# A gated recurrence: from a state per 64-token chunk to a state per pair of chunks

**Trace summary.** How to read it: one execution, slowest core, us unless ns; L and a number is a source line. 1 busy time by engine, 2 the same in 40 slices (tenths; PEclk the granted TensorE clock), 3 DMA queues, 4 the chain that set the end, 5 groups by cost and what they waited for, 6 DMA issues and landing times.

```text
span 1762.7 us, 38266 instructions; the slowest of 8 cores (1752.0 to 1762.7 us)
## 1 busy us (share of the span) xinstructions
PE 1736.4 (99%) x13987; PEld 1189.0 (67%) x13987; DVE 861.4 (49%) x1821; ACT 684.7 (39%) x1397; POOL 249.9 (14%) x475
## 2 busy tenths in 40 slices
PE   7999999999999999999999999999999999999998
PEld 4666666666676666676667666666666666666667
DVE  4667752222465646656656554674572223522225
ACT  6223331111266766676667622432241111311113
POOL 2111311111210100100100111111111111111100
PEclk9999999999999999999999999999999999999999
DMA  9955787557974661741742797678756656895632
GB/s 184 210 84 77 127 140 109 84 85 127 176 135 80 106 128 56 123 105 57 144 89 65 143 190 129 108 158 155 141 95 122 103 110 107 149 179 96 116 53 97
DMA packets 101461, 208.89 MB, mean 119 GB/s; under 512 B 12064, under 2 KB 40992, under 8 KB 100128
## 3 DMA queue, kind: packets, MB, share of 16 engines
q0 software_dynamic: 63936, 113.27, 46.1%
q1 hardware_dynamic: 37200, 93.14, 18.1%
q10 hardware_dynamic: 144, 0.03, 0.0%
HBM read 289.42 MB, written 74.22 MB: 206 GB/s over the span
## 4 chain that ended last, share of the span: by engine, by line
PE 96%; DVE 1%; issue 1%; ACT 1%; DMA 1%; DVEq 0%; ACTq 0%; POOLq 0%
PE ps L713 96%; DMA wr<-w_gu 0%; DVE fw L732 0%; DVE ht L736 0%; DVE xr L736 0%; DMA xr<-x_in 0%; PE ps L1438 0%; ACT fw L717 0%; DVE ar L732 0%; ACT xr L717 0%; DVE S L1472 0%; ACT fw L741 0%; DVE xr L726 0%; ACT xr L724 0%; ACT fw L719 0%
## 5 line engine op out<-in xcount | busy, mean ns | idle before, releaser
L713 PE MATMUL ps<-ht,wr 128*128 128x342 bf16 (+7 forms) x6912 | 1144.9, 313 | 2.7 <-DMA wr<-w_gu 1.0
L713 PEld LDWEIGHTS ps<-ht,wr 128*128 128x128 bf16 x6912 | 659.7, 98 | 340.0 <-issue 9.4
L713 PE MATMUL ps<-ar,wr 128*128 128x342 bf16 (+4 forms) x2784 | 407.2, 301 | 0.0
L717 ACT ACTIVATE fw<-ps 128x342 f32<-128x342 f32 (+3 forms) x406 | 193.2, 479 | 537.1 <-PE ps L713 536.6
L713 PEld LDWEIGHTS ps<-ar,wr 128*128 128x128 bf16 x2784 | 265.6, 98 | 119.9 <-issue 0.3
L732 DVE TENSOR_TENSOR ar<-ps,fw 128x342 bf16<-128x342 f32 (+3 forms) x222 | 122.9, 558 | 331.2 <-PE ps L713 321.7
L732 DVE TENSOR_TENSOR fw<-ps,fw 128x342 f32<-128x342 f32 (+2 forms) x276 | 140.3, 513 | 152.4 <-PE ps L713 138.7
L713 PE MATMUL ps<-wr,ht 128*128 128x128 bf16 (+1 forms) x2080 | 200.5, 221 | 0.6 <-DVE ar L732 0.5
L741 ACT ACTIVATE fw<-xr 128x342 f32<-128x342 f32 (+6 forms) x177 | 82.1, 475 | 268.7 <-DVE xr L736 226.6
L713 PEld LDWEIGHTS ps<-wr,ht 128*128 128x128 bf16 (+1 forms) x2080 | 155.4, 114 | 26.8 <-issue 4.0
L753 POOL DMA_DIRECT2D wr<-w_gu x176 | 93.1, 531 | 463.3 <-PE ps L713 425.5
(11 more groups left out here) (123 smaller groups left out, 918.5 us busy)
## 6 DMA issues: line engine op xcount, KB each, us to landing
wr<-w_gu POOLq DMA_DIRECT2D x176, 256.0 KB, 6.3
wr<-w_mg POOLq DMA_DIRECT2D x64, 256.0 KB, 6.4
wr<-w_dn POOLq DMA_DIRECT2D x60, 256.0 KB, 4.7
wr<-w_qkv POOLq DMA_DIRECT2D x36, 256.0 KB, 10.3
wr<-w_dn POOLq DMA_DIRECT2D x30, 192.0 KB, 4.4
xd_scratch<-xr SPq DMA_DIRECT2D x32, 171.0 KB, 7.2
xr<-xd_scratch SPq DMA_DIRECT2D x16, 342.0 KB, 9.3
y_out<-xr SPq DMA_DIRECT2D x16, 342.0 KB, 6.8
```

What stands on the lines that cost most here:

```text
L713: P.op(PE, lambda e: e.matmul(o(), lhsT=l(), rhs=r(), start=start, stop=stop, skip_group_check=True), reads=rd, writes=wr)
L717: P.op(ACT, lambda e: e.activation(out=o(), in_=i(), func=func, scale=scale), reads=rd, writes=wr, lead=lead)
```

**Old kernel.**

| what | us |
|---|---|
| median of 3 runs | 1761.65 |
| lowest and highest | 1760.58, 1764.44 |
| profiled execution, its own time | 1764.44 |
| its span (slowest core) | 1762.7 |
| TensorE busy | 1736.4 (99%) |
| VectorE busy | 861.4 (49%) |
| ScalarE busy | 684.7 (39%) |
| GpSimd busy | 249.9 (14%) |

**Reference program.**

```python
def hgrn2_chunk(S0, q, k, v, logf):
    # S_t = diag(f_t) S_{t-1} + k_t v_t^T,  o_t = S_t^T q_t
    b = jnp.cumsum(logf, axis=2)
    diff = b[:, :, :, None, :] - b[:, :, None, :, :]
    ...
    A = jnp.einsum('bhtk,bhsk,bhtsk->bhts', q, k, decay)
    o = jnp.einsum('bhts,bhsv->bhtv', A, v) + jnp.einsum('bhtk,bhkv->bhtv', q * jnp.exp(b), S0)
    b_end = b[:, :, -1:, :]
    S1 = jnp.exp(b_end[:, :, 0, :, None]) * S0 + jnp.einsum('bhsk,bhsv->bhkv', k * jnp.exp(b_end - b), v)
    return S1, o
```

**Change tried.** The state is carried over pairs of 64-token chunks (128 tokens), four steps a tile. The decay of a pair, `eb[9::2]`, is the product of the decays of its two chunks. `kx` is `kd` with the keys of the first chunk times that chunk's decay (those of the second times 1), `kd2` is `kx` times the second chunk's decay, and `qx` is the second chunk's `qd` times the first chunk's decay. The score block is made in two halves of 64 queries: first-chunk queries against `kd`, second-chunk queries against `kx`, under the plain causal mask of 128.

```diff
-        qd, kd, kd2, eb = s1.new(), s1.new(), s1.new(), ebp.new()
-        ebv = lambda: eb.t
+        qd, kd, kx, kd2, qx, eb = s1.new(), s1.new(), s1.new(), s1.new(), s1.new(), ebp.new()
+        ebv = lambda: eb.t.rearrange("p (k c t) -> p c k t", k=2, t=2)
+        P.op(POOL, lambda e: e.memset(eb.t[:, 1:8:2], 1.0), writes=[eb.d])
         actf(lambda: qd.t, lambda: lq(), AF.Exp, [lq.d], [qd.d])
+        actf(lambda: ebv()[:, :, :, 0], lambda: sg()[:, 63:512:64].rearrange("p (c k) -> p c k", k=2), AF.Exp, [sg.d], [eb.d])
         actf(lambda: kd.t, lambda: lf(), AF.Exp, [lf.d, dvc], [kd.d], scale=-1.0, bias=lno[:, h:h + 1])
-        actf(ebv, lambda: sg()[:, 63:512:64], AF.Exp, [sg.d], [eb.d])
+        tt(lambda: eb.t[:, 9:16:2], lambda: eb.t[:, 0:8:2], lambda: eb.t[:, 8:16:2], ALU.mult, [eb.d], [eb.d])
         r8 = lambda a: a.rearrange("p (c s) -> p c s", s=64)
-        tt(lambda: r8(kd2.t), lambda: r8(kd.t), lambda: ebv().unsqueeze(2).to_broadcast([128, 8, 64]), ALU.mult, [kd.d, eb.d], [kd2.d], xtra={DVE: 265.0})
+        r4 = lambda a: a.rearrange("p (c s) -> p c s", s=128)
+        tt(lambda: r8(kx.t), lambda: r8(kd.t), lambda: eb.t[:, 0:8].unsqueeze(2).to_broadcast([128, 8, 64]), ALU.mult, [kd.d, eb.d], [kx.d], xtra={DVE: 265.0})
+        tt(lambda: r4(kd2.t), lambda: r4(kx.t), lambda: eb.t[:, 8:16:2].unsqueeze(2).to_broadcast([128, 4, 128]), ALU.mult, [kx.d, eb.d], [kd2.d], xtra={DVE: 265.0})
+        tt(lambda: r8(qx.t[:, 0:256]), lambda: r4(qd.t)[:, :, 64:128], lambda: eb.t[:, 0:8:2].unsqueeze(2).to_broadcast([128, 4, 64]), ALU.mult,
+           [qd.d, eb.d], [qx.d], xtra={DVE: 130.0})
...
-        kts = [s1.new(), s1.new()]
-        for k in range(2):
-            kt_evac(kts[k], vc[:, 16 + k:17 + k], tv, tp)
+        kt = s1.new()
+        evac(lambda: kt.t, lambda: tv(0, 512), [tp.d], [kt.d])
         at = ps.new()
         for p in range(4):
-            mm(... at.t[:, p * 128:(p + 1) * 128], kd.t[:, p * 128:(p + 1) * 128], qd.t[:, p * 128:(p + 1) * 128] ...)
+            for k, st_ in ((0, kd), (1, kx)):
+                c0 = p * 128 + k * 64
+                mm(... at.t[:, c0:c0 + 64], st_.t[:, p * 128:(p + 1) * 128], qd.t[:, c0:c0 + 64] ...)
...
-        for odd in range(2):
-            su = ps.new()
...
+        su = ps.new()
+        for p in range(4):
+            mm(... su.t[:, p * 128:(p + 1) * 128], kt.t[:, p * 128:(p + 1) * 128], vt.t[:, p * 128:(p + 1) * 128] ...)
-        for cc in range(8):
+        for p in range(4):
...
+                mm(... oo.t[:, p * 128:p * 128 + 64], ob_(), qd.t[:, p * 128:p * 128 + 64] ...)
+                mm(... oo.t[:, p * 128 + 64:(p + 1) * 128], ob_(), qx.t[:, p * 64:(p + 1) * 64] ...)
+                P.op(DVE, ... e.scalar_tensor_tensor(out=S(), in0=S(), scalar=eb.t[:, 9 + 2 * p:10 + 2 * p], in1=su.t[:, p * 128:(p + 1) * 128], ...))
```

More of the change, by code:

```diff
@@ L657, in build_nc @@
     m_back = nc.alloc_sbuf_tensor("m_back", [128, 512], BF16)
-    m_hg = nc.alloc_sbuf_tensor("m_hg", [128, 128], BF16)
     m_own1 = nc.alloc_sbuf_tensor("m_own1", [128, 128], BF16)
@@ L673, in build_nc @@
     zst = nc.alloc_sbuf_tensor("zst", [128, 4 * 36], F32)
-    ebt = nc.alloc_sbuf_tensor("ebt", [128, 48], F32)
-    ebp = P.pool("eb", [ebt[:, i * 8:(i + 1) * 8] for i in range(6)])
+    ebt = nc.alloc_sbuf_tensor("ebt", [128, 96], F32)
+    ebp = P.pool("eb", [ebt[:, i * 16:(i + 1) * 16] for i in range(6)])
     mTA = xrb(HA * 4, 16384).rearrange("p (c n) -> p c n", c=8)
@@ L697, in build_nc @@
     dxd = [[Dep() for _ in range(8)] for _ in range(6)]
-    dvec, dvc, dof, dob, did, dmo, dmb, dmh, drst, dsel = [Dep() for _ in range(10)]
+    dvec, dvc, dof, dob, did, dmo, dmb, drst, dsel = [Dep() for _ in range(9)]
     dS = [Dep() for _ in range(4)]
@@ L980, in build_nc @@
     P.op(DVE, lambda e: e.memset(ones_f[:, :], 1.0), writes=[dof])
-    for k_ in range(2):
-        P.op(DVE, lambda e, k_=k_: e.memset(vc[64 * k_:64 * k_ + 64, 16 + k_:17 + k_], 1.0), writes=[dvc])
-        P.op(DVE, lambda e, k_=k_: e.memset(vc[64 - 64 * k_:128 - 64 * k_, 16 + k_:17 + k_], 0.0), writes=[dvc])
     def load_x(ti, parts, after):
@@ L1016, in masks @@
         t = fw.new()
-        P.op(POOL, lambda e: e.memset(t.t[:, 0:384], 1.0), writes=[t.d])
+        P.op(POOL, lambda e: e.memset(t.t[:, 0:256], 1.0), writes=[t.d])
         P.op(POOL, lambda e: e.affine_select(out=t.t[:, 0:128], in_=t.t[:, 0:128], compare_op=ALU.is_ge, fill=0.0,
@@ L1024, in masks @@
             P.op(POOL, lambda e, j=j: e.tensor_copy(out=m_back[:, j * 128:(j + 1) * 128], in_=t.t[:, 128:256]), reads=[t.d], writes=[dmb])
-        P.op(POOL, lambda e: e.tensor_copy(out=t.t[:, 256:384], in_=t.t[:, 0:128]), reads=[t.d], writes=[t.d])
-        P.op(POOL, lambda e: e.memset(t.t[0:64, 320:384], 0.0), writes=[t.d])
-        P.op(POOL, lambda e: e.tensor_copy(out=m_hg[:, :], in_=t.t[:, 256:384]), reads=[t.d], writes=[dmh])
         r4 = lambda a: a.rearrange("p (u r) -> p r u", r=4)
@@ L1439, in hg_tile @@
                  reads=[kd2.d, did], writes=[tp.d])
-        kts = [s1.new(), s1.new()]
-        for k in range(2):
-            kt_evac(kts[k], vc[:, 16 + k:17 + k], tv, tp)
+        kt = s1.new()
+        evac(lambda: kt.t, lambda: tv(0, 512), [tp.d], [kt.d])
         at = ps.new()
         for p in range(4):
-            mm(lambda p=p: at.t[:, p * 128:(p + 1) * 128], lambda p=p: kd.t[:, p * 128:(p + 1) * 128], lambda p=p: qd.t[:, p * 128:(p + 1) * 128],
-               p == 0, True, [kd.d, qd.d], [at.d])
+            for k, st_ in ((0, kd), (1, kx)):
+                c0 = p * 128 + k * 64
+                mm(lambda c0=c0: at.t[:, c0:c0 + 64], lambda p=p, st_=st_: st_.t[:, p * 128:(p + 1) * 128], lambda c0=c0: qd.t[:, c0:c0 + 64],
+                   p == 0 and k == 0, True, [st_.d, qd.d], [at.d])
         am = s1.new()
-        p4 = lambda a: a.rearrange("p (j n) -> p j n", n=128)
-        tt(lambda: p4(am.t), lambda: p4(at.t[:, :]), lambda: m_hg[:, :].unsqueeze(1).to_broadcast([128, 4, 128]), ALU.mult, [at.d, dmh], [am.d])
+        tt(lambda: am.t, lambda: at.t[:, :], lambda: m_own[:, :], ALU.mult, [at.d, dmo], [am.d])
         oo = ps.new()
@@ L1454, in hg_tile @@
         S = lambda: S4[:, h * 128:(h + 1) * 128]
-        sus = []
-        for odd in range(2):
-            su = ps.new()
[L1458 to L1462, removed]
-        for cc in range(8):
+        su = ps.new()
+        for p in range(4):
+            mm(lambda p=p: su.t[:, p * 128:(p + 1) * 128], lambda p=p: kt.t[:, p * 128:(p + 1) * 128], lambda p=p: vt.t[:, p * 128:(p + 1) * 128],
+               p == 0, True, [kt.d, vt.d], [su.d])
@@ L1464, in hg_tile @@
+        for p in range(4):
             nb = sq4.new()
-            su, q = sus[cc % 2], cc // 2
-            if ti == 0 and cc == 0:
-                P.op(DVE, lambda e, q=q, su=su: e.tensor_copy(out=S(), in_=su.t[:, q * 128:(q + 1) * 128]), reads=[su.d], writes=[dS[h]])
+            if ti == 0 and p == 0:
+                P.op(DVE, lambda e: e.tensor_copy(out=S(), in_=su.t[:, 0:128]), reads=[su.d], writes=[dS[h]])
             else:
                 ob_, od_ = st["S"]
[L1470 to L1473, removed]
@@ L1474, in hg_tile @@
-            if not (ti == 3 and cc == 7):
+                mm(lambda p=p: oo.t[:, p * 128:p * 128 + 64], lambda ob_=ob_: ob_(), lambda p=p: qd.t[:, p * 128:p * 128 + 64],
+                   False, False, [od_, qd.d], [oo.d])
+                mm(lambda p=p: oo.t[:, p * 128 + 64:(p + 1) * 128], lambda ob_=ob_: ob_(), lambda p=p: qx.t[:, p * 64:(p + 1) * 64],
+                   False, p == 3, [od_, qx.d], [oo.d])
+                P.op(DVE, lambda e, p=p: e.scalar_tensor_tensor(out=S(), in0=S(), scalar=eb.t[:, 9 + 2 * p:10 + 2 * p], in1=su.t[:, p * 128:(p + 1) * 128],
+                                                                op0=ALU.mult, op1=ALU.add), reads=[su.d, eb.d, dS[h]], writes=[dS[h]])
@@ L1475, in hg_tile @@
+            if not (ti == 3 and p == 3):
                 sv = lambda nb=nb: nb.t
@@ L1478, in hg_tile @@
         hg_norm(h, oo, t0, 512)
[L1480 to L1483, removed]
     def hg_norm(h, oo, t0, n):
```

**Forecast.** The prediction took TensorE as the bound where recurrence and attention share it. From 1761.65 us it took 1.5 us for less TensorE work and 2 us for waits, giving about 1758 us, range 1752 to 1765.

**After the run.** The edit hardly moved the run time (-0.46%).

The changed kernel takes 1754.35 us (median of 9 runs, 1753.02 at the least) beside 1762.94 us of the kernel before (9 runs). The ratio of the two kernels' times is 0.9954, with a 95% interval from 0.9944 to 0.9963.

The account below looks back on a forecast made before the run.

Parts of the forecast that it names:

- a shorter TensorE stream: On TensorE in the recurrence: 128 swaps to shorter matmuls over 16 tiles give back at most 2.3 us, estimated 1.5 us.
- fewer idle moments: On TensorE where attention and recurrence share it: of 5.57 us idle in the worst stretch, 2 us of waits go.
- TensorE bounds the kernel there: Where recurrence and attention share TensorE: busy 94.43 and 99.43 of 100 us, so only its work and idle time count.
- 9 and 20 were forecast: Vector engines, off the path: VectorE some 9 us and ScalarE some 20 us less work.
- gives back at most 18 ns: Recurrence matmuls on TensorE: swapping a 128-column matmul (about 55 ns) for a 64-column one (about 37 ns) saves up to 18 ns.
- The 37 ns: On TensorE: time per weight load, from 25 loads in a run of short matmuls taking 0.98 us.
- The other side: New schedule, longer way from decay to keys: a new stall like the 5.57 us one, about 1766 us; slower given 0.20.

**Why the prediction was right in direction and half in size.**

The forecast was 1758 us, 3.65 us less, from two gains: a shorter TensorE stream (1.5 us) and fewer idle moments (2 us). Measured were 8.1 us less. **The main cause is that TensorE waits less in the mixer, where attention and recurrence share it: 16.0 us of short waits became 8.4 on the mean core, of which the waits for the recurrent state alone fell from 4.2 to 0.1 us; the shorter stream gave another 3.6 us, and a new stall of DMA origin took about 4.2 us back.** The time came out inside the stated range, 1752 to 1765 us, partly by luck: both gains were forecast too small, and a stall of another kind than the one feared took a part back. Without it, with the bulk copies spaced as before, the changed kernel stands at 1750.6 us by its ratio (1747.9 to 1753.2), about the lower end of that range or below it.

- *TensorE bounds the kernel there, and only its work and waits move the end.* Right. TensorE is busy for over 99 of 100 us in both windows of the changed kernel. VectorE and ScalarE lost 13 and 14 us of busy time, where 9 and 20 were forecast; no run tests by itself whether that moved the time.
- *A matmul cut from 128 to 64 columns gives back at most 18 ns.* Mis-sized. The 37 ns came from weight loads in a run of mixed short matmuls. From start to start 128 columns take 56 ns and 64 columns 29 ns, so each gives back 27 ns: 3.6 us in all with the four matmuls that go, not 1.5. Half of the update matmuls left out of the old kernel alone gave a ratio of 0.9966, 6.0 us: its stream was 3.58 us shorter, and 2.1 us of other waits went with the matmuls. Put back into the changed kernel they cost 5.6 us, compared without the new stall.
- *About 2 us of waits go.* This is the step that failed. It took the idle time of TensorE from busy time, 5.57 us in the worst 100 us. Of these, 5.0 us were two stops in which TensorE waited for no other engine; they ended some 1.5 us after a packet of instructions had come in by DMA, and are very likely waits for instructions. Only 0.5 us were waits for ScalarE. Busy time counts a matmul's whole recorded length, 192 ns at 64 columns, where the next can start after 29, and so hides waits under about 0.2 us and shortens longer ones. By the starts there were 16.0 us of short waits, and 7.5 went. That the chain's length makes them was tested from both sides: four steps a tile in the old kernel with all its columns gave a ratio of 0.9917 and left 0.9 of 4.2 us of waits for the state; eight steps put back into the changed kernel raised those waits from 0.1 to 1.9 us and its ratio from 0.9954 to 0.9967, with intervals that overlap. Over all short waits the steps are worth 5.7 us in the old kernel and 2.2 in the changed one. So the steps are not all of it: the update matmuls that went (2.1 us of waits), the old kernel's scaled evictions (not tried), its second PSUM tile (1.3 us of waits when put back) and the order may play in. Both runs also change how many additions and casts VectorE and ScalarE do. How all these share the 7.5 us is open.
- *The other side: a new stall, by the longer way from the decay to the keys, would end at 1766 us.* A new stall came, of 2.5 to 5.3 us on the cores read, but by another way: the program paces bulk cache copies by its estimate of TensorE's work, a shorter estimate moved one copy ahead of two stores, and memory that the stores still read was released late. With the copies spaced as before, and the matmuls in the same order, the ratio was 0.9930 instead of 0.9954, though on five cores the clock stood at half near 603 or 690 us instead.
- *An accident of the order?* Not excluded for a part. The old kernel in one other order went to 0.9985, a third of the change's gain (two thirds at the lower end of the interval), by fewer stalls, which in the changed kernel did not shrink. But the changed kernel in one other order had 2.7 us more of short waits, so some of the 7.5 us may be its order. The fall of the waits for the state is beyond that: in every order tried they were 4.2 us or more in the old kernel with eight steps, and 1.02 us or less in either kernel with four.

Four steps alone in the old kernel gained 14.6 us, against 10.1 us on the mean core by starts. Its cores lay between 1746.2 and 1749.7 us, those of the kernel before between 1752.0 and 1762.7. The metric takes the slowest core, and stalls with a halved clock behind them fall on some cores and not on others: the two slowest cores of the kernel before had 9.9 and 8.7 us of stalls, its mean core 5.7, the mean core with four steps 1.4. So 4.3 us of the 10.1 are such stalls, and nothing shows that the shorter chain is what took them away.

**What to carry to other kernels.**

On an engine that looks 99% busy, read the time from one matmul's start to the next and take off what the shape needs; that shows the waits which busy time covers, and a chain whose every step feeds that engine is the first place to look. Ask of an idle stretch what ended it before counting it as a wait that the change will shorten. When a change shortens the stream by which a program paces its background copies, look again at what those copies now stand ahead of. Compare kernels in which the stall has been taken out, or a gain and a stall of the same size pass for no effect.

**What the runs showed of the hardware.**

A matmul of 64 columns with its own weight load of 128 columns went at 29 ns from start to start, just over half of the 56 ns at 128 columns: the loads did not bound it. One more bulk copy of 1022 KB issued 0.6 us behind another made the next store of 171 KB land 16.5 us after its issue instead of 8.0 on core 3; over all profiled cores it was 7.1 to 15.5 us behind one copy and 16.5 to 21.2 behind two. After idle times of 2.5 to 7.7 us at about 500 us in the changed kernel and one variant of it the granted clock of TensorE stood at half for some microseconds (0.57 on average over the next 8 us on one core), where with one copy the same stretch stayed at full clock. Stops of 0.8 to 5.0 us, many of them inside runs of short matmuls (near 562 and 605 us), wait for no other engine. Of 93 in the mixers of all profiled kernels, 92 ended 0.97 to 1.71 us after an instruction packet of 16 KB on queue q8 was done: TensorE very likely waited there for its instructions, though no run changed that.
